# Token lists from a table in memory instead of one-hot products, with the router ahead of the shared expert

### What is the reference?

```python
def _moe(x2, w_router, b_router, w1, w3, w2, ws1, ws3, ws2):
    scores = jax.nn.sigmoid(x2 @ w_router)              # 512 x 64
    sel = scores + b_router
    ...                                                 # best 4 of 8 groups of experts
    exp_idx = lax.top_k(jnp.where(exp_mask, sel, -jnp.inf), TOP_K)[1]   # 8 of 64
    gate = jnp.take_along_axis(scores, exp_idx, axis=1)
    gate = gate / gate.sum(-1, keepdims=True) * ROUTED_SCALE
    ...                                                 # for each expert e, its tokens toks, their gates gs
        xb = x2[toks]
        hb = jax.nn.silu(xb @ w1[e]) * (xb @ w3[e])     # 1024 -> 256
        return (hb @ w2[e]) * gs[:, None]               # 256 -> 1024
    ...
    shared = (jax.nn.silu(x2 @ ws1) * (x2 @ ws3)) @ ws2
    return routed + shared
```

### What was edited?

The 64 lists of a layer are made once, ahead of the experts. For each tile VectorE turns a token's eight chosen experts and its ranks into eight places of a table in memory, and GpSimd scatters a (token, gate) pair to each place, 8 instructions a tile. A place that nothing is written to holds token 512, from a blank table copied in at the start. The lists are read back with six loads into 96 partitions, once a layer. In the expert loop the one-hot instructions, the list products and the reads of them are gone; GpSimd copies an index column, gathers and scatters 96 entries always, without the count and its branches, and entries with token 512 are skipped by the bounds check in both. The router runs first, tile by tile, with the choice (`choose`) and the places (`put`) of a tile made as soon as its logits are there, and the shared expert's products come behind and between; the stores of the shared expert's sums move from GpSimd's queue to the weights' queue (SyncE).

```diff
...
+    blank[:, :, 0] = SEQ
...
+        def store_sums(l, t):
+            sp.wait_ge(S[l]["yout"], t + 1)
+            sp.dma_start(sums[l][t * P:(t + 1) * P, :], xn[:, t, :]).then_inc(s_acc_out[l], 16)
...
+                            if n == 2 and u == 1:
+                                store_sums(l, 0)
+                            elif n == 2 and u == 2:
+                                for t in range(1, TILES):
+                                    store_sums(l, t)
...
-        def store_sums(l):
+        def fill_table(l):
+
+            places = table[l].rearrange("r (e k) -> (r e) k", k=2)
+            pool.wait_ge(S[l]["blank"], 16)
             for t in range(TILES):
-                pool.wait_ge(S[l]["yout"], t + 1)
-                landed = s_acc_out[l] if t < TILES - 1 else s_acc_last[l]
-                pool.dma_start(sums[l][t * P:(t + 1) * P, :], xn[:, t, :]).then_inc(landed, 16)
-                if t == 0:
-                    pool.dma_start(sums[l][SEQ:SEQ + CAP, :], xn[0:CAP, 0, :]).then_inc(s_acc_out[l], 16)
-            pool.wait_ge(S[l]["rows_out"], 16 * TILES)
-            pool.wait_ge(s_acc_out[l], 16 * TILES)
-
+                pool.wait_ge(S[l]["entry"], t + 1)
+                for k in range(TOP_K):
+                    pool.indirect_dma_start(
+                        places, bass.IndirectOffsetOnAxis(ap=entry_at[:, t, k:k + 1].bitcast(U32), axis=0),
+                        entry[:, t, k, :], None).then_inc(S[l]["table"], 16)
+            pool.wait_ge(S[l]["table"], 16 * TILES * TOP_K)
+
+        def load_lists(l, rnd):
+
+            src = table[l].rearrange("(r b a) x -> r b a x", a=16, b=SPREAD)
+            for k in range(SPREAD):
+                pool.dma_start(lists[k:CAP:SPREAD].rearrange("p e k -> p (e k)"),
+                               src[bass.ds(rnd, 1), k].rearrange("r a x -> (r a) x")).then_inc(S[l]["lists"], 16)
+            pool.wait_ge(S[l]["lists"], 16 * SPREAD * (rnd + 1))
+            hold_waits()
...
-            def rows_moved(n, rnd, move, landed):
-
-                tokens = pool.value_load(counts[0:1, bass.ds(n.expert, 1)], min_val=0, max_val=SEQ)
-
-                def at_least(k):
-                    if k == len(MOVED) - 1:
-                        move(MOVED[k]).then_inc(landed, 16)
-                        return
-                    with pool.If(tokens > rnd * CAP + MOVED[k]):
-                        at_least(k + 1)
-                    with pool.Else():
-                        move(MOVED[k]).then_inc(landed, 16)
-
-                at_least(0)
...
+            def body(b, valid):
+                if valid(3):
+                    n = b.after(3)
+                    pool.tensor_copy(index[0:CAP, n.ring(8):n.ring(8) + 1],
+                                     lists[0:CAP, bass.ds(n.expert, 1), 0].bitcast(I32)).then_inc(s["index"], 1)
+                    pool.wait_ge(s["index"], n.times(1, 1 - 4))
+                    if n.at(0):
+                        pool.wait_ge(s["logits"], TILES)
+                        pool.wait_ge(s["rows_even"], 32)
+                        pool.wait_ge(s["rows_odd"], 32)
+                    elif n.at(2):
+                        pool.wait_ge(s_acc_out[l], 16 * TILES)
+                    elif not n.before(4):
+                        pool.wait_ge(s["xTready"], n.times(1, 1 - 4))
+                    hold_waits()
+                    pool.indirect_dma_start(
+                        xg[n.ring(4)][0:CAP, :], None, rows[:, :],
+                        bass.IndirectOffsetOnAxis(ap=index[0:CAP, n.ring(8):n.ring(8) + 1].bitcast(U32), axis=0),
+                        bounds_check=SEQ - 1, oob_is_err=False).then_inc(s_xg[l][n.ring(4)], 16)
+                if valid(-2):
+                    n = b.after(-2)
+                    pool.wait_ge(s["yout"], n.times(1, 1))
+                    if not n.at(0):
+                        before = n.after(-1)
+                        pool.wait_ge(s_scat[l][before.ring(2)], before.turns(2, 16))
+                    hold_waits()
+                    pool.indirect_dma_start(
+                        sums[l][:, :],
+                        bass.IndirectOffsetOnAxis(ap=index[0:CAP, n.ring(8):n.ring(8) + 1].bitcast(U32), axis=0),
+                        yo[n.ring(2)][0:CAP, :], None, bounds_check=SEQ - 1, oob_is_err=False,
+                        compute_op=ALU.add).then_inc(s_scat[l][n.ring(2)], 16)
...
+        def choose(l, t):
+
+            dve.wait_ge(once["prob"], TILES * l + t + 1)
+            if t == 0:
+                dve.wait_ge(s_moe_const, 32 * (l + 1))
+            link(dve.tensor_tensor(sel, prob[:, t], router_bias, ALU.add))
+            for g in range(EXPERT_GROUPS):
...
+            link(dve.max(etop, sel))
+            link(dve.match_replace(rest, etop, sel, TAKEN))
             link(dve.tensor_scalar(rest, rest, TAKEN, None, ALU.is_equal))
-            dve.tensor_copy(chosen, rest).then_inc(once["chosen"], 1)
-
-            link(dve.tensor_tensor(prob, prob, rest, ALU.mult))
-            link(dve.tensor_reduce(gsum, prob, AX.X, ALU.add))
+            dve.tensor_copy(chosen[:, t], rest).then_inc(once["chosen"], 1)
...
+        def put(l, t):
+
+            dve.wait_ge(once["ranked"], TILES * l + t + 1)
+            link(dve.scalar_tensor_tensor(out=place, in0=ps_list[:, t * EXPERTS:(t + 1) * EXPERTS],
+                                          scalar=float(EXPERTS), in1=number, op0=ALU.mult, op1=ALU.add))
+            link(dve.tensor_tensor(place, place, chosen[:, t], ALU.mult))
+            link(dve.max(place_top, place))
+            dve.tensor_scalar(entry_at[:, t], place_top, -1.0, None, ALU.add)
+            shape = [P, TOP_K, EXPERTS]
+            link(dve.tensor_tensor(matched, place.unsqueeze(1).to_broadcast(shape),
+                                   place_top.unsqueeze(2).to_broadcast(shape), ALU.is_equal))
+            link(dve.tensor_tensor(matched, matched, prob[:, t].unsqueeze(1).to_broadcast(shape), ALU.mult))
+            dve.tensor_reduce(entry[:, t, :, 1], matched, AX.X, ALU.add).then_inc(S[l]["entry"], 1)
...
-            def slots_matched(n, pair):
-
-                if n.at(0):
-                    dve.wait_ge(s["rows_out"], 16 * TILES)
-                    dve.wait_ge(s["xTready"], TILES)
-                else:
-                    dve.wait_ge(s["listed"], n.after(-4).turns(4))
-                one_hot = oh[:, pair].rearrange("p t (e s) -> p t e s", e=2)
-                dve.tensor_tensor(one_hot,
-                                  ranks[:, :, bass.ds(n.expert + 2 * pair, 2)].unsqueeze(3)
-                                  .to_broadcast([P, TILES, 2, CAP]),
-                                  slots.unsqueeze(1).unsqueeze(1).to_broadcast([P, TILES, 2, CAP]),
-                                  ALU.is_equal).then_inc(s["oh"], 1)
...
-            def listed_rows(n):
-
-                dve.wait_ge(s["listed"], n.turns(4))
-                found = ps_list[0:CAP, 0:4 * TAB].rearrange("p (e k) -> p e k", e=4)
-                dve.tensor_reduce(slot_sum[0:CAP], found[:, :, 0:2], AX.X, ALU.add).then_inc(s["slotrow"], 1)
-                dve.wait_ge(s["slotrow"], n.turns(4, 2) - 1)
-                dve.scalar_tensor_tensor(out=slot_row[0:CAP], in0=found[:, :, 2], scalar=dummy[0:CAP, 0:1],
-                                         in1=slot_sum[0:CAP], op0=ALU.mult, op1=ALU.add).then_inc(s["slotrow"], 1)
-                dve.wait_ge(s["slotrow"], n.turns(4, 2))
-                if not n.at(0):
-                    dve.wait_ge(s["idxcopy"], n.times(1, -4))
-                    for k in range(4):
-                        dve.wait_ge(s_xg[l][k], n.after(-4).turns(4, 16))
-                dve.tensor_scalar(index[0:CAP], slot_row[0:CAP], dummy[0:CAP, 1:2], None,
-                                  ALU.add).then_inc(s["index"], 1)
...
-                if b.ring(4) == 0 and valid(4):
-                    listed_rows(b.after(4))
...
+            tile_tail(1)
+            choose(l, 0)
+            tile_tail(2)
+            choose(l, 1)
+            put(l, 0)
+            tile_tail(3)
+            shared_tails(l, 2)
+            choose(l, 2)
+            tile_hidden(0)
+            put(l, 1)
+            hidden_tail(l, Step(0, 0), P)
+            choose(l, 3)
+            tile_hidden(1)
+            first_expert(l, 0)
+            put(l, 2)
+            hidden_tail(l, Step(0, 1), P)
+            shared_tile(l, 0)
+            tile_hidden(2)
+            put(l, 3)
+            first_expert(l, 1)
+            hidden_tail(l, Step(0, 2), P)
+            shared_tile(l, 1)
+            tile_hidden(3)
+            hidden_tail(l, Step(0, 3), P)
+            shared_tile(l, 2)
             first_expert(l, 2)
-            hidden(l, Step(0, TILES - 2), P)
-            hidden_tail(l, Step(0, TILES - 2), P)
-
-        def token_table(l):
-
-            number = dummy[:, 1:2]
+            shared_tile(l, 3)
+            most_chosen(l)
...
+            def rank(t):
+                if t == 0:
```

(144 more changed lines are left out.)

285 lines of the change are left out of this document (99 added, 186 removed).

### Where does the old version spend its time?

The page is one execution under the profiler, slowest core; times in us unless marked ns, Lnnn a source line. Parts: engine busy times, 40 slices in busy tenths (PEclk is TensorE's granted clock), DMA queues, the critical chain, the costliest instruction groups (busy, mean ns, idle before and its releaser), DMA issues. The chain is left out here.

```text
span 1979.0 us, 28680 instructions
## 1 busy us (share of the span) xinstructions
PE 1698.7 (86%) x8348; PEld 1263.6 (64%) x8348; DVE 1442.7 (73%) x2040; ACT 1174.2 (59%) x1544; POOL 570.0 (29%) x452
## 2 busy tenths in 40 slices
PE   6838989999999999938899893899999999999991
PEld 5726666666666666626688772666666666666660
DVE  5556777778887888946557554778887887888883
ACT  2416667677776768830244341667776776767770
POOL 1123443434232223211000012443344422323322
PEclk9959899899999899978779996999999998899996
DMA  5736999999999999951120263799999999999983
GB/s 205 263 107 226 309 313 336 313 332 333 336 338 339 332 334 341 329 183 64 35 83 1 104 221 105 233 301 336 328 337 317 330 339 334 344 336 336 343 284 102
DMA packets 146550, 518.54 MB, mean 262 GB/s; under 512 B 19616, under 2 KB 21024, under 8 KB 146464
## 3 DMA queue, kind: packets, MB, share of 16 engines
q1 hardware_dynamic: 120128, 432.57, 59.5%
q0 software_dynamic: 26336, 84.96, 18.3%
HBM read 472.62 MB, written 49.28 MB: 264 GB/s over the span
## 5 line engine op out<-in xcount | busy, mean ns | idle before, releaser
L1310 PE MATMUL psum<-split,xT 128*96 128x512 f32 (+1 forms) x3744 | 966.8, 417 | 25.8 <-DVE xT L897 18.8
L886 DVE TENSOR_TENSOR split<-raw,split 128x1024 fp32r<-128x1024 f32 x780 | 908.6, 1218 | 12.8 <-ACT split L645 12.8
L1310 PEld LDWEIGHTS psum<-split,xT 128*96 128x96 f32 (+1 forms) x3744 | 655.9, 179 | 283.6 <-DVE xT L897 20.0
L645 ACT ACTIVATE split<-raw 128x1024 fp32r<-128x1024 f32 x780 | 766.9, 1053 | 19.7 <-PE psum L1310 19.7
L608 POOL DMA_INDIRECT sums<-xn,work x128 | 224.9, 1757 | 784.6 <-issue 778.7
L1310 PE MATMUL psum<-split,hT 128*96 128x512 f32 (+1 forms) x1632 | 403.4, 396 | 7.3 <-DVE hT L907 7.2
L1310 PEld LDWEIGHTS psum<-split,hT 128*96 128x96 f32 (+1 forms) x1632 | 268.0, 165 | 119.4 <-DVE hT L907 9.5
L650 ACT ACTIVATE xT<-psum 128x768 fp32r<-128x768 f32 (+1 forms) x144 | 119.7, 831 | 271.9 <-PE psum L1316 271.9
L732 ACT ACTIVATE xn<-psum,work 96x1024 f32<-96x1024 f32 x128 | 142.2, 1111 | 180.7 <-PE psum L1310 180.7
L897 DVE TENSOR_TENSOR xT<-psum,xT 128x384 fp32r<-128x384 f32 (+1 forms) x288 | 151.1, 566 | 102.7 <-ACT xT L650 102.3
L587 POOL DMA_INDIRECT xn<-rows,work x64 | 101.0, 1578 | 166.5 <-issue 150.0
(11 more groups left out here) (148 smaller groups left out, 1049.2 us busy)
## 6 DMA issues: line engine op xcount, KB each, us to landing
raw<-in_expert_w SPq DMA_DIRECT2D x768, 512.0 KB, 8.2
raw<-in_shared_w SPq DMA_DIRECT2D x12, 512.0 KB, 11.3
raw<-in_attn_wqkv SPq DMA_DIRECT2D x8, 768.0 KB, 7.1
rows<-work POOLq DMA_DIRECT2D x8, 512.0 KB, 4.1
sums<-xn POOLq DMA_DIRECT2D x8, 512.0 KB, 4.3
xn<-sums POOLq DMA_DIRECT2D x8, 512.0 KB, 4.9
raw<-in_attn_wo SPq DMA_DIRECT2D x8, 512.0 KB, 4.3
xn<-in_x SPq DMA_DIRECT2D x4, 512.0 KB, 11.1
```

The lines of the kernel that those rows point to most:

```text
L645: act.activation(split_slot(slot)[:, 0, cols], raw_slot(slot)[:, cols], ACT.Copy).then_inc(S[l]["head"], 1)
L886: dve.tensor_tensor(w[:, 1, cols], raw_slot(slot)[:, cols], w[:, 0, cols].bitcast(F32), ALU.subtract).then_inc(S[l]["tail"], 1)
L1310: mm = pe.matmul(out_ap, stationary(a), moving(b), start=first and k == 0, stop=last and k == len(PASSES) - 1)
```

### How fast was the old version?

| | before |
|---|---|
| median of 3 runs | 1989.09 us (1977.09 to 1997.88) |
| the profiled execution | 1980.83 us, span 1979.0 us |
| TensorE matmul busy | 1698.7 us (86%) |
| VectorE busy | 1442.7 us (73%) |
| ScalarE busy | 1174.2 us (59%) |
| GpSimd busy | 570.0 us (29%) |
| mean granted TensorE clock | 0.894 |
| moved by DMA | 518.54 MB, mean 262 GB/s |
| share of 16 DMA engines, hardware queue / software queue | 59.5% / 18.3% |

### What did the forecast say?

DMA, nearly full, was taken to bound the expert loop once lists were gone. From 1989 us, 64 for the loops, 20 for their first stretches and 20 for the starts came off: 1885 us, range 1800 to 1945.

### Did it help?

The kernel now needs 6.2% less time.

| | before | after |
|---|---|---|
| median (4 runs each) | 1993.49 us (1977.09 to 2008.64) | 1863.65 us (1861.53 to 1869.41) |
| span of the profiled execution | 1979.0 us | 1861.6 us |
| layer 0's expert loop, first to last product | 709.88 us | 651.90 us |
| layer 1's expert loop | 705.77 us | 647.84 us |
| busy TensorE / VectorE / ScalarE | 1698.7 / 1442.7 / 1174.2 us | 1597.9 / 1400.4 / 1190.0 us |

The ratio after to before is 0.9379 (95% interval 0.9313 to 0.9445): 6.2% faster.

A forecast was written before the change was run, and what follows sets the result against it.

The forecast's parts named there:

- the two mechanisms of the loop: Expert loop: list products cost TensorE time; nearly full DMA keeps most of the possible 220 us from arriving.
- Two terms: Expert loops: 64 us saved, perhaps 20 more in first stretches; start of the experts: 10 us saved a layer, 20 in all.
- The list products in the loop cost TensorE time: Expert loop: an expert takes 9.20 us without a list, 14.20 with one, 11.30 behind it; about 10.9 over four.
- Most of the possible 220 us would not arrive, because DMA was nearly full: Expert loop: engines would allow 220 us less over 128 experts, but DMA share is already 0.99 at 328 GB/s.
- The 9.2 us an expert: Expert loop: time an expert that TensorE and VectorE would allow without lists, for about 10.9 with them.
- The size of the loop's term: Expert loops: 64 us saved over 128 experts, perhaps 20 more from the first expert stretches of both layers.
- the ceiling of 352 GB/s: Expert loop: DMA moves an expert's 3.67 MB at 352 GB/s in 10.4 us, 0.5 below 10.9.
- The start of the loops: Start of the experts: TensorE waits 17.42 us for rows; longer chain, begun earlier beside shared products, saves 10 us a layer.
- The strongest way to be slower: Before the experts: 32 scatters a layer at 5.36 us add about 94 a layer; about 2093 us; slower by over 1%: 0.06.

### Why was the prediction right, and where its terms were off?

The kernel went from 1993.5 to 1863.7 us, with a ratio of 0.938; 1885 us, with 1800 to 1945, had been forecast. The direction, the size and the two mechanisms of the loop held. Two terms missed by about 30 us each, in opposite directions, and that they cancelled was luck.

- **The list products in the loop cost TensorE time: right, and the main cause of the gain.** Every four experts TensorE waited 1.9 us for a one-hot, ran 16 small matmuls in 2.2 us, and ran the next product in 7.9 us for 5.8, at a lower granted clock. With just the list work put back into the new kernel, its results unused, it took 1965.0 us, 101 of the 130 us more than the new kernel's 1863.7; its two loops took 83 us more, of the 116 they had lost. That run put back VectorE's part of the list work with TensorE's, so it does not split the two. The clock part: the granted clock was 0.92 over the expert with the list and 0.79 over the one behind it, means that lie between the levels of 1.2 and 2.4 GHz, and 1.00 over the expert ahead of them. The Trainium skill, TensorE: Matmul & The Clock Gate, section "HAM oscillation — how this bites in real kernels", tells of a loop in which TensorE waits for a transfer at each step and starts each next step at the low clock; the waits there are longer than the 1.9 us here. The trace agrees in that the lower clock comes back with the lists: over the whole loop the granted clock is 0.93 with them and 0.98 without.
- **Most of the possible 220 us would not arrive, because DMA was nearly full: right in the mechanism, not in "most".** The loops fell by 58 us each, to 10.2 us an expert and not to 9.2: 116 of the 220 us, a little over half, did arrive. In the new kernel ScalarE waits 122 us for weights, and the DMA share over the loop is 1.00. With transfers of half the columns the new kernel took 1782.0 us, 82 less, at a share of 0.81, and its loops 613.2 and 611.9 us. With the list work and half columns together it took 1958.7 us, and its loops 693.9 and 693.4. So without that limit the list work costs 162 us in the two loops, and with it 83: 79 us of what its removal could have given went into waiting for weights. The 9.2 us an expert, read from a single window, was too low as well: with short transfers it was 9.6.
- **The size of the loop's term was too small: 84 us forecast, 116 measured.** The step that failed is the ceiling of 352 GB/s, read from two windows of 14 and 11 us of the old kernel. Windows that short do not give a limit: four experts in a row of the new kernel moved 329 to 370 GB/s. Over 560 us of layer 0's loop, at the same DMA share of 1.03, the new kernel moved 360 GB/s (368 in the best 100 us), and 3.67 MB at that rate are 10.2 us an expert, as measured, for the 10.4 worked out. Over 128 experts 0.25 us are 32 us. The Trainium skill, DMA: Bandwidth & Descriptors, section "Where 436 GB/s comes from", puts what the main memory gives one core near 358 GB/s, half of what a stack gives its two. Here one core ran alone, its 360 and 368 lie a little above that, and the measurement decides.
- **The start of the loops: 10 us saved a layer were forecast, 5 were lost.** The step that failed is that the new chain "begins earlier and runs beside the shared expert's products". Its beginning gained little: with the router's products in front, TensorE ran the first 29 us of the tiles' products at a granted clock of 0.53, for 0.94 before, and the last tile's router product ended at 87.8 us, for 92.0. Behind it the chain was too long to hide: VectorE had the last places at 109.0 us, but GpSimd works off the scatters at one every 1.27 us and was 16.6 us behind; the wait for them to land took 6.3 us and the read-back 9.3, while the dense stage was over by 125.6 (109.1 before). TensorE then waited 20.3 us for the first rows. The first product of the experts came at 150.6 us, for 145.1, and in layer 1 the stage ahead of it became 4.9 us longer. The sum had no price for the scatters and none for a lower clock. No run put the old order of the router back, so how much of the loss each of the two brings is open.
- **Not in the sum: 12 us** between the loops and at the end (drain, attention, last norm). The first of these, 9.3 us, goes with a granted clock of 0.86 for 0.83 in that stretch; no run takes it apart.
- **The branches and the padded rows** had been given no price. Taken out of the old kernel by themselves they gave 1974.8 us for 1994.8, 20 us of the 130, with the loops of the profiled execution no shorter. The new kernel with the list work back still ran its loops in 690.8 and 692.3 us, for 709.9 and 705.8 in the old one, so 33 of the 116 us are left. They may come from the old order in which GpSimd's next gathers waited for lists whose reading waited for earlier gathers (VectorE idle 68.9 us for that in the old trace). That was read from the trace and not run by itself: their cause is not shown.
- **The strongest way to be slower**, scatters at 5.36 us each, did not occur: they took 1.02 us each in the mean.

### What carries over to other kernels?

Work in a loop that makes TensorE wait costs its time three times: the wait, the work, and the lower clock behind it; price it from windows that cut the loop into its periods, not from the group's busy time. Before counting on the whole of such a gain, look at the DMA share: a stage at 0.95 with TensorE as its limit had only 8% to give before the weights' landing took over. A product moved ahead is not early by its place in the order alone: look at the granted clock of the stretch that it makes, the router's products lost 7.7 us of their lead to it (three of them took 5.31 us for 2.76). And a table built by many small scatters must be priced on the engine that issues them, one by one up to the last landing and the read-back, even when the work that feeds it starts early.

### What did the runs show of the hardware?

- Halving the partitions of a transfer did not halve its DMA time: in the mean of the weights' queue a packet took 262 ns instead of 155, at 207 GB/s with the engines' share at 1.03. Halving the columns, and with them the packets' size, did lower it: 95 ns a packet. (The means count the few small packets of the queue.)
- DMA share near 1.0 has two meanings. In the old kernel's loop it was 0.95 while nothing waited for weights; in the new one 1.00 with 122 us of waits. The time to landing tells them apart: 8.2 us in the median before, 11.9 after.
- In layer 0 a router product of 24 matmuls with 64 columns took 5.31 us for the new kernel's first three tiles, in a stretch with a granted clock of 0.53, and 2.76 us for its fourth tile and in the old kernel.
- GpSimd's copy of one index column took 0.18 us at the start of the loop but 1.15 us in the mean of all 128. It is off the path, and no run here shows why.
